# One decoder layer on eight cores: another order of the first loads, and the step of the attention stage turned round

### What does this kernel compute?

```python
h = rms_norm(x, norm1_g)
z = h @ w_in                                   # 1024 x 3584: Q, K, V of 8 heads of 64; q, f, i, g of 4 heads of 128
for window, dilation in ((128, 1), (512, 4), (2048, 16)):
    o_b, lse_b = dilated_branch(qa, ka, va, window, dilation, slopes)   # banded softmax over keys t, t-d, t-2d, ...
ya = sum(softmax(lses) * outs)
oh = rms_norm(hgrn2_recurrence(q, f, i, lb), hg_onorm_g) * silu(g)     # gated linear recurrence
x = x + concat(ya, oh) @ w_out
x = x + cross_attention(rms_norm(x), rms_norm(mem) @ w_mkv) @ w_mo     # 4 heads of 256, 256 memory rows
x = x + square(relu(rms_norm(x) @ w_ff1)) @ w_ff2                      # 4096 hidden
```

### What was edited?

The first loads: the first quarter of the first weights is issued ahead of x, the gains leave from ScalarE's queue, and the second tile of x comes in halves with semaphores of its own, is multiplied with the gains on VectorE (before: GpSimd) and cast in halves. The casts of the fourth panel (c = 3) stand in slots 4 and 5 of the order of ScalarE and VectorE (before: 6 and 7). In the middle stage TensorE does scores, transposes (2 steps behind), sums (3 behind; before: 4) and then the projection; before the projection and the sums stood ahead of the transposes. ScalarE does the exponential of a step first and then copies the transposes of 2 steps behind (before: those of 3 behind, ahead of the exponential), and reads the sums of dilation 4 one step earlier. VectorE reads the sums of dilation 16 at the end of the step 3 behind (before: at the start of the step 5 behind). Two of the four pairs of the staged queries `q4` are made before the first scores, and the other two behind the first and second score. ScalarE's two first casts of the memory weights stand ahead of the steps. The hunks left out below hold the two more semaphores, and the tile's number as a second argument of the helpers that work on halves.

```diff
...
@@ -321,7 +321,7 @@
         split_at = {}
         for c in range(2, len(panels)):
             for half in range(2):
-                split_at.setdefault((1 if c == 2 else first_slot[c - 1]) + half, []).append((c, half))
+                split_at.setdefault({2: 1, 3: 4}.get(c, first_slot[c - 1]) + half, []).append((c, half))
         assert len(panels) % 2 == 1
         split_at.setdefault(first_slot[-1], []).append((len(panels), 0))
@@ -329,19 +329,16 @@
         def _(sp):
             def load_x_t(n):
-                if n == 2:
-                    sp.wait_ge(a0_ready, 2)
-                elif n > 2:
-                    sp.wait_ge(a_ready, n - 2)
+                if n in (2, 3):
+                    sp.wait_ge(a0_ready, 2 * n - 2)
+                elif n > 3:
+                    sp.wait_ge(a_ready, n - 3)
                 src = io["x_t"][ORDER[n]] if n < TILES else io["mem_t"][n - TILES]
-                for half in range(2) if n == 0 else ():
-                    part = slice(half * HK, (half + 1) * HK)
-                    sp.dma_start(x_t[:, 0, part], src[:, part]).then_inc(x0_landed[half], 16)
-                    if half == 0:
-                        for i in range(2):
-                            sp.dma_start(gains[:, i], io["norm_gains"][i]).then_inc(gains_landed, 16)
-                        load_first(0)
-                if n:
+                if n < 2:
+                    for half in range(2):
+                        part = slice(half * HK, (half + 1) * HK)
+                        sp.dma_start(x_t[:, n, part], src[:, part]).then_inc(x0_landed[2 * n + half], 16)
+                else:
                     sp.dma_start(x_t[:, n % 2], src).then_inc(x_t_landed[n % 2], 16)
             def load_x(n):
@@ -371,6 +368,7 @@
             def load_first(q):
                 sp.dma_start(quarter(raw, q), quarter(io[f"w_{weight}"][column], q)).then_inc(raw0_landed[q], 16)
+            load_first(0)
             load_x_t(0)
             sp.wait_ge(x0_landed[0], 16)
             for q in range(1, 4):
@@ -437,10 +435,6 @@
         @block.gpsimd
         def _(pool):
             pool.memset(ones, 1.0).then_inc(ones_set, 1)
-            pool.wait_ge(gains_landed, 32)
-            pool.wait_ge(x_t_landed[1], 16)
-            pool.tensor_tensor(x_t[:, 1], x_t[:, 1], gains[:, 0].unsqueeze(2).broadcast_to([P, KT, P]), ALU.mult
-                               ).then_inc(gained, 1)
             for i in range(NS):
                 s = at(i, "f rows")
...
@@ -492,17 +486,20 @@
                     nc.scalar.preload_act_table_set(name)
                     loaded[0] = name
+            for i in range(2):
+                act.dma_start(gains[:, i], io["norm_gains"][i]).then_inc(gains_landed, 16)
             functions(LOG_EXP)
             def first_high_weights(q):
                 act.wait_ge(raw0_landed[q], 16)
                 act.activation(quarter(w_hi0, q), quarter(raw, q), ACT.Copy).then_inc(w0_hi_ready[q], 1)
-            first_high_part(0)
             first_high_weights(0)
-            first_high_part(1)
+            for half in range(2):
+                first_high_part(0, half)
             for q in range(1, 4):
                 first_high_weights(q)
-            high_part(1)
+            for half in range(2):
+                first_high_part(1, half)
             high_part(2)
             square(0)
             square(1)
...
@@ -686,14 +683,18 @@
             dve.wait_ge(gains_landed, 32)
-            first_scale_x(0)
-            first_low_x(0)
+            first_scale_x(0, 0)
             first_low_weights(0)
-            first_scale_x(1)
-            first_low_x(1)
-            for q in range(1, 4):
+            first_low_x(0, 0)
+            first_scale_x(0, 1)
+            first_low_weights(1)
+            first_low_x(0, 1)
+            for q in range(2, 4):
                 first_low_weights(q)
-            low_x(1)
+            for half in range(2):
+                first_scale_x(1, half)
+            for half in range(2):
+                first_low_x(1, half)
             for n in range(2, RING):
                 gain_and_low(n)
             for half in range(2):
...
@@ -1463,26 +1464,19 @@
                     dve.tensor_scalar(q_t[:, :, n * P:(n + 1) * P], turn_bank(n).rearrange("p (k c) -> p k c", k=4),
                                       gain[:], None, ALU.mult).then_inc(q_staged, 1)
                 dve.wait_ge(q_staged, OWN_TILES)
-                for pair in range(4):
-                    for half in range(2):
-                        x = dve.tensor_scalar(q4[:, :, pair, half * HD:(half + 1) * HD],
-                                              q_t[:, pair].rearrange("p (q d) -> p d q", d=4),
-                                              half_of[:, half:half + 1], None, ALU.mult)
-                    x.then_inc(q4_ready, 1)
+                for pair in range(2):
+                    stage_pair(pair)
+
+            def stage_pair(pair):
+
+                for half in range(2):
+                    x = dve.tensor_scalar(q4[:, :, pair, half * HD:(half + 1) * HD],
+                                          q_t[:, pair].rearrange("p (q d) -> p d q", d=4),
+                                          half_of[:, half:half + 1], None, ALU.mult)
+                x.then_inc(q4_ready, 1)
             def attention():
                 for s in range(STEPS_ALL):
-                    x = unit(s - 5, 16)
-                    if x and x.last:
-
-                        dve.wait_ge(pv_done, x.u + 1)
-                        if x.r == 3:
-                            dve.wait_ge(parity_set, 2)
-                        group = o_acc.rearrange("p (r c) -> p r c", c=P)
-                        dve.tensor_scalar(o16_even[:], group[:, :, 0:HD], even[:, 0:1], None, ALU.mult).then_inc(even_kept, 1)
-                        dve.wait_ge(even_kept, x.group - 3)
-                        dve.scalar_tensor_tensor(o16[:, x.r - 3:x.r + 1, 0:HD], group[:, :, HD:], even[:, 1:2], o16_even[:],
-                                                 ALU.mult, ALU.add).then_inc(sums16_read, 1)
                     x, bank = unit(s), score[:, s % 2]
                     if s < len(items) and not by_scalar(s):
                         dve.wait_ge(score_full, s + 1)
@@ -1501,6 +1495,8 @@
                         dve.memset(a_gate[:, x.p:x.p + 1], 0.0)
                         dve.tensor_tensor_reduce(p_sb[:, x.ring, 0:x.keys], bank[:, 0:x.keys], bias, -1.0, 3e38,
                                                  ALU.add, ALU.min, least_of).then_inc(score_read, 1)
+                    if s < 2:
+                        stage_pair(2 + s)
                     if 0 <= s - first_q1 < 8:
                         half, pair = 1 - (s - first_q1) // 4, (s - first_q1) % 4
@@ -1539,6 +1535,17 @@
                     if s == LAST + 5:
                         join_last(1)
                     memory(s)
+                    x = unit(s - 3, 16)
+                    if x and x.last:
+
+                        dve.wait_ge(pv_done, x.u + 1)
+                        if x.r == 3:
+                            dve.wait_ge(parity_set, 2)
+                        group = o_acc.rearrange("p (r c) -> p r c", c=P)
+                        dve.tensor_scalar(o16_even[:], group[:, :, 0:HD], even[:, 0:1], None, ALU.mult).then_inc(even_kept, 1)
+                        dve.wait_ge(even_kept, x.group - 3)
+                        dve.scalar_tensor_tensor(o16[:, x.r - 3:x.r + 1, 0:HD], group[:, :, HD:], even[:, 1:2], o16_even[:],
+                                                 ALU.mult, ALU.add).then_inc(sums16_read, 1)
                     yield
             def differences(u, lev):
@@ -1745,7 +1752,7 @@
             def memory(s):
-                for n, k in halves_at(s, -4):
+                for n, k in halves_at(s, -4) if s else []:
                     act.wait_ge(m_w_landed[n % 2], 16 * (n // 2))
                     act.wait_ge(mem_done, 4 * (n - 2) + 2 * (k + 1))
                     act.activation(m_w_hi[:, n % 2, k], m_w_raw[:, n % 2, k], ACT.Copy).then_inc(m_w_hi_ready, 1)
@@ -1793,25 +1800,6 @@
             def attention():
                 for s in range(STEPS_ALL):
-                    x = unit(s - 5)
-                    if x and x.dilation == 4 and x.last:
-                        act.wait_ge(pv_done, x.u + 1)
-
-                        for half in range(2):
-                            at = slice(half * HD, (half + 1) * HD)
-                            last = act.activation(o4[at, x.r, :, 0:HD],
-                                                  o_acc[at].rearrange("p (k e) -> p k e", k=4)[:, :, at], ACT.Copy)
-                        last.then_inc(sums_read, 1)
-                    x = unit(s - 3)
-                    if x:
-
-                        act.wait_ge(pt_full, x.u + 1)
-                        act.wait_ge(pv_done, max(x.u - 3, 0))
-                        if x.keys == 2 * P:
```

(69 more changed lines are left out.)

### What did one profiled run look like?

How to read it: one execution, slowest core, us unless ns; L and a number is a source line. 1 busy time by engine, 2 the same in 40 slices (tenths; PEclk the granted TensorE clock), 3 DMA queues, 4 the chain that set the end, 5 groups by cost and what they waited for, 6 DMA issues and landing times. The chain is left out here.

```text
span 861.3 us, 12444 instructions; the slowest of 8 cores (848.9 to 861.3 us)
## 1 busy us (share of the span) xinstructions
PE 818.7 (95%) x4570; PEld 690.6 (80%) x4570; DVE 517.6 (60%) x935; ACT 454.1 (53%) x774; POOL 72.3 (8%) x91
## 2 busy tenths in 40 slices
PE   3999998999999999999979999979999999999998
PEld 2888976888888888888868766768877899889896
DVE  4666655626764476626467667586766664736462
ACT  3666345546654576553346774653663654545350
POOL 1000100002000110200044052010000000000000
PEclk9999999999999999999999999999999999999999
DMA  8976265364534434224378587537442456455551
GB/s 224 293 240 215 97 208 183 123 219 147 184 122 137 160 137 165 77 97 165 104 216 219 163 231 227 168 122 285 171 147 98 134 177 229 148 210 180 197 195 49
DMA packets 43164, 147.76 MB, mean 172 GB/s; under 512 B 10208, under 2 KB 10592, under 8 KB 32992
## 3 DMA queue, kind: packets, MB, share of 16 engines
q1 hardware_dynamic: 37632, 137.00, 48.7%
q10 hardware_dynamic: 5472, 9.96, 3.1%
HBM read 134.85 MB, written 12.09 MB: 171 GB/s over the span
## 5 line engine op out<-in xcount | busy, mean ns | idle before, releaser
L2400 DVE TENSOR_TENSOR fin_w_lo<-raw,fin_w_hi 128x2048 fp32r<-128x2048 f32 x42 | 95.8, 2290 | 63.3 <-ACT fin_w_hi L2310 63.3
L2310 ACT ACTIVATE fin_w_hi<-raw 128x2048 fp32r<-128x2048 f32 x42 | 80.0, 1909 | 49.8 <-PE fin_total L2716 24.9
L818 PE MATMUL ctx_acc<-ctx_w_hi,keep_a_hi 128*128 128x512 f32 x208 | 82.2, 395 | 14.1 <-DVE ctx_w_lo L663 11.8
L645 DVE TENSOR_TENSOR ctx_w_lo<-raw,ctx_w_hi 128x2048 fp32r<-128x2048 f32 x27 | 61.8, 2288 | 54.8 <-ACT ctx_w_hi L485 54.8
L818 PE MATMUL ctx_acc<-ctx_w_lo,keep_a_hi 128*128 128x512 f32 x208 | 81.6, 392 | 0.0
L818 PE MATMUL ctx_acc<-ctx_w_hi,keep_a_lo 128*128 128x512 f32 x208 | 81.4, 392 | 0.0
L818 PE MATMUL ctx_acc<-ctx_w_hi,ctx_a_hi 128*128 128x512 f32 x200 | 77.9, 389 | 0.0
L818 PE MATMUL ctx_acc<-ctx_w_hi,ctx_a_lo 128*128 128x512 f32 x200 | 77.8, 389 | 0.0
L818 PE MATMUL ctx_acc<-ctx_w_lo,ctx_a_hi 128*128 128x512 f32 x200 | 77.8, 389 | 0.0
L2693 PE MATMUL fin_acc<-fin_a_hi,fin_w_hi 128*128 128x256 f32 x240 | 67.4, 281 | 2.2 <-ACT fin_z L2378 2.2
L2693 PE MATMUL fin_acc<-fin_a_hi,fin_w_lo 128*128 128x256 f32 x240 | 67.0, 279 | 0.0
(11 more groups left out here) (332 smaller groups left out, 1959.2 us busy)
## 6 DMA issues: line engine op xcount, KB each, us to landing
raw<-in_w_in SPq DMA_DIRECT2D x36, 1024.0 KB, 6.0
raw<-in_w_ff SPq DMA_DIRECT2D x32, 1024.0 KB, 5.9
keep_y<-in_x_rows SPq DMA_DIRECT2D x16, 512.0 KB, 8.0
ctx_x_t<-in_x_t SPq DMA_DIRECT2D x15, 512.0 KB, 6.6
mix_m_w_raw<-in_w_mkv SPq DMA_DIRECT2D x14, 512.0 KB, 5.9
raw<-k_rows SPq DMA_DIRECT2D x23, 256.0 KB, 4.6
mix_v<-v_rows SPq DMA_DIRECT2D x20, 256.0 KB, 5.9
k_rows<-keep_v ACTq DMA_DIRECT2D x16, 256.0 KB, 2.9
```

The source lines that it names most:

```text
L645: dve.tensor_tensor(w_lo[c % 2][half], raw[:, half], w_hi[c % 2][half].bitcast(F32), ALU.subtract).then_inc(w_ready[half], 1)
L818: mm = pe.matmul(out, left, right, start=(k == 0 and j == 0), stop=(k == KT - 1 and j == 2))
L2310: act.activation(w_hi[:, c % 2, half], raw[:, half], ACT.Copy).then_inc(w_hi_ready[half], 1)
L2400: dve.tensor_tensor(w_lo[:, c % 2, half], raw[:, half], w_hi[:, c % 2, half].bitcast(F32), ALU.subtract).then_inc(w_ready[half], 1)
```

### How long did it take before?

| what | before |
|---|---|
| time, median of 2 runs | 867.67 us (860.93 to 874.42) |
| time of the profiled execution | 863.14 us |
| its span, slowest core | 861.3 us (the 8 cores: 848.9 to 861.3) |
| TensorE busy | 818.7 us, 95% of the span |
| VectorE, ScalarE, GpSimd busy | 517.6 us (60%), 454.1 us (53%), 72.3 us (8%) |
| TensorE busy, 0 to 10 us and 10 to 20 us | 0.00 and 7.70 us |
| TensorE busy, 440 to 460 us, 500 to 520 us | 16.96 us, 19.11 us |
| TensorE busy, 560 to 580 us | 14.55 us |
| share of the DMA engines' time, 10 to 30 us | 0.93 to 0.99 |

### Did it help?

Change in run time: +1.4%.

The change made the kernel slower. The median is 875.4 us (7 runs) against 863.4 us (6 runs of the kernel before), and the ratio of the two is 1.0144, 95% interval 1.0128 to 1.0161: about 12 us.

The account below looks back on a forecast made before the run. TensorE, busy 95% of the span, was taken as the bound, so only its idle time could be won. From 863.14 us, -2.5 - 3 - 1 + 2 = -4.5 us gave 859 us, range 851 to 869.

Parts of the forecast that it names:

- The projection's place costs 2 us, over the 16 units of the last attention part.: Middle stage: transposes ahead of the projection leave TensorE less work during a 2.2 us chain; charged 2 us over 16 steps.
- ScalarE's copy right behind its exponential, and the first queries earlier, win 3 us.: Middle stage: copy no longer behind the weights' casts, first queries at VectorE 2 us earlier; 3 us won from TensorE's waits.
- One step less of lag, about 1 us.: Middle stage: one step less of lag was claimed to win about 1 us.
- 2.5 us are won at the start.: Kernel start: first weights' quarter about 1.3 us earlier and the second tile's 1.72 us extra wait gone; 2.5 us in all.
- The projections behind pass the gain on, and the earlier casts change nothing: After the start: projections wait for almost nothing, so keep the 2.5 us; the fourth panel's earlier casts gain or lose nothing.
- the other side: Middle stage: chain binds in all 48 units, 0.3 us each, 14 us more less 2.5: 875 us; no separate chance given.

### Why was the prediction wrong?

It forecast 859 us, 4.5 us less than the profiled execution before; the kernel took 875.4 us and is slower by 1.44%.

**The main cause.** In the middle stage TensorE's order puts the transposes and the sums ahead of the memory projection. Both wait for ScalarE's copy of the transposed weights, and that copy stands in ScalarE's program behind the exponential of a score that TensorE has only just issued: score, VectorE, exponential, copy. Before the change the projection, three matmuls that start 0.33 and 0.23 us apart and need nothing of this, ran while the chain did. Now it stands behind the wait. This order alone, put into the kernel before, lengthened the stage from 140.7 to 151.1 us and the time by 1.05%; with the projection alone put back into the changed kernel the stage fell from 153.4 to 141.1 us. The changed first stage alone cost another 0.28% of the time.

**"The projection's place costs 2 us, over the 16 units of the last attention part."** This is the step that failed. Its mechanism was right, a chain of some 2.2 us against a step of 1.74 us, but the size was wrong, because it was charged only where it had been read. The last part did lose 2.5 us, near the 2 us charged. But the attention of dilation 4, which has the same chain, lost 7.9 us and dilation 16 another 1.6. Why dilation 4 loses most is shown in part: TensorE's order alone cost it 4.3 us, and dilation 1 4.2; only with the rest of the change, ScalarE's new order above all, did it become 7.9 and 2.5. With the copy put ahead of the exponential in the changed kernel, dilation 4 lost 1.3 us and dilation 1 nothing. That dilation 1 lost 2.5 us, close to the 2 us charged, is therefore partly luck.

**"ScalarE's copy right behind its exponential, and the first queries earlier, win 3 us."** The waits it started from, 3.6 and 1.1 us, were called the two largest. Between them stood one more for the same copy, and one of the sums:

```profile
PE mix_pt L1931 <- ACT mix_pt_sb L1811: 1.6, 2, 1.3
...
PE mix_o_acc L1944 <- issue: 1.5, 1, 1.5
```

The term has to be read from both sides. In the changed order the copy misses the casts and the recurrence's exponential that stood ahead of it before, and TensorE's order alone costs 10.4 us without that and 12.7 us with the whole change, so with TensorE's new order nothing was won in sum. The copy has also moved from the front of ScalarE's step to a place behind this step's exponential, and the transposes it reads were finished 0.68 us before it began (455.64 to 456.32 us, in one step of dilation 4). With the copy put ahead of the exponential and all else as changed, the stage was 143.1 us. The other parts of this term, the queries staged around the first scores and two casts made early, left the stage at 140.6 us when the step itself was put back, where it was 140.7 before: no gain. The wait of 1.1 us for VectorE went, and waits of 1.6 to 2.0 us in front of the transposes came close behind it.

**"One step less of lag, about 1 us."** Not seen in the changed kernel. With the projection ahead and the sums 3 steps behind, the stage was 141.1 us against 140.7 with the sums 4 behind. Inside it dilation 16 was 2.0 us shorter and dilation 4 and 1 were 1.0 and 0.8 us longer; which of the moved parts did that, no run separates.

**VectorE's reading of the sums of dilation 16**, put ahead of its next reading of a score, had no term. With the projection put back ahead, a wait of 2.2 us in dilation 16 stayed in all eight cores, and the clock fell behind it in seven; with the whole step as before, VectorE's reading too, that wait was 1.54 us and the clock did not fall. In the changed kernel it is 2.8 us. No run moves this reading alone.

**What the prediction did not count: TensorE's clock.** Its granted clock was at 1.00, which is 2.4 GHz, through nearly all of the middle stage before (but for 3.4 us on one of eight cores, and the last 0.6 us or less on three more). After the change it falls to 0.50, 1.2 GHz, once or twice inside the stage in each core. Three stretches of one microsecond of the changed kernel (core 2; the stretch, its length, the busy time of TensorE, its weight loads, VectorE, ScalarE and GpSimd with their instructions, then the granted clock, the share of the DMA engines and GB/s):

```profile
446.00:447.00 1.00, 0.00 (x0) 0.00 (x0) 1.00 (x6) 0.22 (x1) 0.71 (x1) 1.00 0.83 191
449.00:450.00 1.00, 1.00 (x6) 0.90 (x5) 0.22 (x1) 0.78 (x3) 0.14 (x1) 0.50 1.07 387
452.00:453.00 1.00, 0.74 (x6) 0.50 (x5) 0.42 (x1) 1.00 (x5) 0.00 (x0) 1.00 0.51 201
```

The clock fell at 447.8 us, inside a wait of TensorE of 2.30 us in front of the transposes:

```profile
448.13 0.66 PE L1942 MATMUL mix_pt<-ident_sb,mix_p_sb 128*128 128x128 f32 x2 [2.30 <-ACT mix_pt_sb L1821]
```

At 529.45 us a wait of 2.80 us ended, and 0.2 us later the clock fell again. On average the low level lasted 8.3 us of the stage, 7.2 us more than before. The projection's second and third matmul start 0.43 us apart there (449.87 and 450.30 us) in place of 0.23, so about half of that time is lost, an estimate of 3.6 us. With the waits, 6.9 us more, that makes some 10.5 of the 12.7 us; what makes up the rest was not read. The wait of 2.30 us, 2.3 to 2.7 in all eight cores, is not TensorE's order alone: without the rest of the change it was 1.56 us at this place, and with the copy put ahead of the exponential no wait there was above 1 us. The Trainium skill (TensorE: Matmul & The Clock Gate, HAM oscillation — how this bites in real kernels) tells of waits of TensorE that throttle the matmuls behind them. The trace agrees, with the half clock in and behind the 2.30 us wait. The section's rule names longer idle gaps than this one, and here the measurement decides.

**"2.5 us are won at the start."** The step read rightly that the first matmul comes earlier: on the eight cores it is at 9.2 to 10.0 us, before at 9.6 to 11.3. And the second tile's wait, 1.72 us on the slowest core before, is 0.34 us or less. But it did not follow the queue behind the moved load. SyncE waits for the first half of x before it issues the other three quarters of the weights; with a quarter of the weights ahead of it that half lands later, and the quarters go out at 7.13 us on the slowest core, where they went at 3.59. Lines of the changed kernel, core 2:

```profile
7.13 1.28 SPq L369 DMA_DIRECT2D raw<-in_w_in  x3
...
9.83 0.79 PE L819 MATMUL ctx_acc<-ctx_w_hi,keep_a_hi 128*128 128x512 f32 x1 [9.83 <-DVE keep_a_lo L622]
...
15.59 0.79 PE L819 MATMUL ctx_acc<-ctx_w_hi,keep_a_hi 128*128 128x512 f32 x1 [2.83 <-DVE ctx_w_lo L660]
```

The second wait of the first tile, for the second quarter, was 0.48 to 0.77 us in every core before and is 1.7 to 3.6 us in four of eight after. With the new first stage alone the kernel was 0.28% (0.07 to 0.49) slower. **"The projections behind pass the gain on, and the earlier casts change nothing"** is not borne out either: the changed kernel has a wait of 1.2 to 2.6 us for low weights between 107 and 113 us in every core, where before two cores of eight had one (0.6 and 2.6 us). What the earlier casts have to do with it is open. With the new first stage alone and the casts at their old place six of eight cores waited 1.1 us or less there, but waits of 0.6 to 3.5 us appeared at 70 to 77 us; and in the kernel with TensorE's order alone changed, whose first stage is that of the kernel before, one execution had waits at both places and began the middle stage at 434.1 us in place of 431.1.

**The range and the other side.** The range of 851 to 869 us took the middle stage for settled within a few microseconds. The sentence on the other side, the chain bound in all 48 units for 875 us, was the case that came, in its reason, though not as an even 0.3 us in each unit: 7.9, 1.6 and 2.5 us in the three parts. That its 875 us is also the measured time is in part luck, since it counts 14 us where the parts lost 12.0, and takes off 2.5 us at the start that were not won. It should have had a real chance. A sign of it was in the trace: in the middle stage before, ScalarE's exponential waited for VectorE 35 times, 36.9 us in all, so it often ran as soon as its score had been read.

### What carries over to other kernels?

In an engine that takes its instructions in order, an independent piece of work is worth as much as the wait it stands in front of: put it behind the score and ahead of the first instruction that waits for another engine's answer, and before moving it, sum the whole chain that it covers, with everything that stands in the other engine's program ahead of the link. Such a cost, once found in one step, has to be worked out for each kind of step, the busiest ones first. And when a load is put first in a queue, follow what the queue does behind it: a wait that another load satisfied may now hold back the rest.

### What did the runs show of the hardware?

TensorE's granted clock fell from 2.4 to 1.2 GHz in and behind waits of 2.3 to 2.8 us in a stage where it was otherwise busy, and the low level then lasted 3.4 us, on two cores 6.8 us. The length of one wait does not settle it. In the kernel before, TensorE waited 1.54 us in the attention of dilation 16 in all eight cores, and the clock did not fall; with only the first stage changed the same wait came with a fall in two of eight cores (at 517.9 and 522.8 us). With TensorE's order alone changed, the clock fell on one core at 481.0 us, where the longest wait just before was 1.32 us with one of 0.81 us ahead of it. Before the change the longest wait of any core between the stage's first projections and its last steps was 1.5 us, and the mean time at the low level was 1.1 us of 140.7; after it, 8.3 us of 153.4; with the projection put back ahead it was 3.6 us.

Two faults of the step, TensorE's order and the copy's place behind the exponential, did not add up: TensorE's order alone cost 10.4 us, the whole change 12.7, and undoing the one or the other in the changed kernel left 0.4 and 2.4 us. And the place where a stage begins is a poor measure from one execution: with the same first stage the middle stage began at 431.1 us in one and 434.1 in another, means of eight cores.
